# Low parts of the Strassen weight blocks: one GpSimd operation of 1024 columns in place of two of 512

**Profile.** The page is one execution under the profiler, slowest core; times in us unless marked ns, Lnnn a source line. Parts: engine busy times, 40 slices in busy tenths (PEclk is TensorE's granted clock), DMA queues, the critical chain, the costliest instruction groups (busy, mean ns, idle before and its releaser), DMA issues. The chain is left out here.

```text
span 1543.0 us, 28367 instructions
## 1 busy us (share of the span) xinstructions
PE 1512.9 (98%) x11754; PEld 1475.8 (96%) x11754; DVE 1147.5 (74%) x1877; ACT 682.2 (44%) x1140; POOL 634.6 (41%) x410
## 2 busy tenths in 40 slices
PE   8999999999999999999999999999999999999998
PEld 7999999999999999999999999999999999999998
DVE  6348678675784778888896897773675798899896
ACT  5323333334542355445445534662443355545553
POOL 0233313314323446666564343101333376667641
PEclk9999999999999999999999999999999999999999
DMA  9454334213233335433534122001221222322222
GB/s 329 163 180 156 110 105 142 93 53 122 74 119 111 123 123 178 137 124 124 168 120 148 35 83 62 28 1 55 83 82 55 69 76 76 96 82 70 82 83 83
DMA packets 123168, 162.20 MB, mean 105 GB/s; under 512 B 4640, under 2 KB 87584, under 8 KB 123040
## 3 DMA queue, kind: packets, MB, share of 16 engines
q1 hardware_dynamic: 121808, 159.34, 32.1%
q10 hardware_dynamic: 1232, 1.05, 0.2%
HBM read 156.44 MB, written 3.93 MB: 104 GB/s over the span
## 5 line engine op out<-in xcount | busy, mean ns | idle before, releaser
L2033 POOL TENSOR_TENSOR wL<-raw,wH 128x512 fp32r<-128x512 f32 x188 | 303.1, 1638 | 648.0 <-ACT wH L1463 510.0
L1171 PE MATMUL ps<-fx,wH 128*128 128x320 f32 x1120 | 247.9, 310 | 0.8 <-DVE held L2622 0.4
L747 PE MATMUL ps<-hH,wH 128*128 128x320 f32 x704 | 221.1, 314 | 2.0 <-DVE hL L2119 1.3
L747 PE MATMUL ps<-hH,wL 128*128 128x320 f32 x704 | 217.5, 309 | 0.0
L747 PE MATMUL ps<-hL,wH 128*128 128x320 f32 x704 | 217.5, 309 | 0.0
L2033 POOL TENSOR_TENSOR wL<-raw_high,wH 128x512 fp32r<-128x512 f32 x100 | 141.0, 1436 | 128.3 <-ACT wH L1463 114.3
L1171 PEld LDWEIGHTS ps<-fx,wH 128*128 128x128 f32 x1120 | 186.7, 188 | 3.4 <-issue 2.8
L1171 PE MATMUL ps<-fx,wL 128*128 128x320 f32 x560 | 172.9, 309 | 0.0
L747 PE MATMUL ps<-wH,hH 128*128 128x256 f32 x560 | 162.1, 289 | 2.4 <-POOL wL L2033 1.1
L747 PE MATMUL ps<-wL,hH 128*128 128x256 f32 x560 | 158.3, 283 | 0.0
L747 PE MATMUL ps<-wH,hL 128*128 128x256 f32 x560 | 158.3, 283 | 0.0
(11 more groups left out here) (301 smaller groups left out, 3841.7 us busy)
## 6 DMA issues: line engine op xcount, KB each, us to landing
ada<-in_ada_w SPq DMA_DIRECT2D x40, 1024.0 KB, 5.8
raw<-in_mlp_w SPq DMA_DIRECT2D x64, 512.0 KB, 3.8
raw_high<-in_mlp_w SPq DMA_DIRECT2D x64, 512.0 KB, 3.8
raw<-in_even_w_in SPq DMA_DIRECT2D x28, 512.0 KB, 6.0
pre_w<-in_ada_w SPq DMA_DIRECT2D x16, 512.0 KB, 8.8
raw<-in_odd_w_qkv SPq DMA_DIRECT2D x10, 512.0 KB, 3.7
raw<-in_even_w_out SPq DMA_DIRECT2D x8, 512.0 KB, 3.5
raw<-in_odd_w_o SPq DMA_DIRECT2D x6, 512.0 KB, 3.5
```

The source lines that it names most:

```text
L747: last = nc.tensor.matmul(ps[:, bank, 0:width], a_, b_, start=(k == 0 and p_ == 0), stop=(k == nk - 1 and p_ == 2))
L1171: last = nc.tensor.matmul(ps[:, bank, 0:HALF], a_, b_, start=(opens and k == 0 and p_ == 0), stop=(k == nk - 1 and p_ == 2), skip_group_ch ...
L2033: last = nc.gpsimd.tensor_tensor(wL[:, at % 4, cs], source(key)[:, cs], wH[:, at % 4, cs].bitcast(F32), ALU.subtract)
```

**Timings so far.**

- time, median of 3 (lowest to highest): 1545.82 us (1545.58 to 1546.28)
- span of the profiled execution: 1543.0 us
- TensorE busy: 1512.9 us (98%)
- VectorE busy: 1147.5 us (74%)
- ScalarE busy: 682.2 us (44%)
- GpSimd busy: 634.6 us (41%), 410 instructions
- granted TensorE clock, mean: 0.998 of full speed
- VectorE busy from 1290 to 1400 us (second layer's Strassen cycles): 97.44 of 110 us
- TensorE waiting for GpSimd's `wL` from 530 to 840 us (first layer's cycles): none among its waits

**Reference program.**

```python
D_MODEL = 1024
D_FF = 4 * D_MODEL
...
        h = rmsnorm(x, norm_g[layer, 1]) * (1 + sc2) + sh2
        x = x + g2 * (jnp.square(jax.nn.relu(h @ mlp_w1[layer])) @ mlp_w2[layer])
```

**Change tried.**

`lo(key)` is GpSimd's function for the low part of one block. Before, it makes each block in two operations of 512 columns. After, the `p` and `q` blocks (106 of the 196 blocks that GpSimd makes: 36 `p`, 70 `q`) are made in one operation of 1024 columns; the other blocks keep their two. What is waited for, the order of the blocks and the signal at the end of each stay as they were.

```diff
                 at = BLOCK_AT[key]
                 pool.wait_ge(wh_done, at + 1)
-                for c0 in (0, 512):
-                    cs = slice(c0, c0 + 512)
+                w_ = 1024 if key[0] in ("p", "q") else 512
+                for c0 in range(0, 1024, w_):
+                    cs = slice(c0, c0 + w_)
                     last = nc.gpsimd.tensor_tensor(wL[:, at % 4, cs], source(key)[:, cs], wH[:, at % 4, cs].bitcast(F32),
                                                    ALU.subtract)
                     if key == (T_MLP0, 0) and c0 == 0:
```

**Forecast.** TensorE (98% busy) was taken to bound the kernel; 5 x 0.8 (second layer) + 5 x 0.1 (first layer) - 1 (T3's earlier end) = +3.5 us gave 1549.3 us, range 1543.2 to 1554.5.

**Outcome.**

| | before | after |
|---|---|---|
| time, median (lowest to highest) | 1545.7 us (1545.1 to 1546.28) | 1565.37 us (1564.62 to 1567.94) |
| span of the profiled execution | 1543.0 us | 1563.5 us |
| VectorE busy | 1147.5 us | 1202.7 us |
| GpSimd busy, instructions | 634.6 us, 410 | 572.1 us, 304 |
| from GpSimd's first T2 block to its last, first layer | 272.8 us | 282.8 us |

A forecast was written before the change was run, and what follows sets the result against it.

The forecast's parts named there:

- That the engines exclude each other, operation by operation: VectorE against GpSimd: after the change VectorE waits up to 2.36 us in place of 1.28, GpSimd once in place of twice.
- One row of the prediction: Timeline row: VectorE's subtraction begun at 1375.28 takes 2.29 us, ending 1.1 us after GpSimd's supposed first half, ended at 1376.45.
- The fixed part saved, 0.2 us a block: GpSimd's merged blocks: one fixed part less each; second layer's T2 ready 0.2 us earlier, T3 0.4 us.
- the 1.8 us that the prediction gave for the saved fixed parts: Second layer's T2 and T3 products: earlier readiness by the fixed parts alone, 4 x 0.4 + 0.2 = 1.8 us.
- The path: Second layer's cycles: VectorE's delays pile up, T2's sum ends 1 to 3 us later, more than TensorE's 1.5 us wait can hide.
- 0.1 us a cycle in the first layer: First layer's five cycles: no such TensorE waits, more TensorE work and some slack, so a loss of 0.1 us each.
- 0.8 us a cycle in the second layer: Second layer's five cycles: T2's later sum costs about 0.8 us each, from following one cycle through.
- The way to the other side: VectorE's waits grow only where it has slack, GpSimd's blocks come earlier: 1543.0 us; faster by over 0.2% given chance 0.14.

**Why the prediction was wrong.**

The main cause of the measured +19.7 us (1545.7 to 1565.37 us): GpSimd and VectorE exclude each other for the length of one operation, and with operations of 2.41 us in place of 1.28 us VectorE, which the Strassen cycles nearly fill, is held so much longer beside the `q` blocks (those of the MLP's second matrix) that its slack in each cycle is used up; TensorE then waits for VectorE, which brings the operands of the `q` products and takes the products out of PSUM. With the `q` blocks alone in one operation the kernel took 1567.9 us; with only the blocks T1 and B22 of each seven `q` blocks put back to two operations, 20 of the 106, it took 1545.57 us. Over both layers' cycles VectorE was held 131.7 us in place of 78.0 us, though fewer of its operations met GpSimd (84 in place of 107).

- **That the engines exclude each other, operation by operation, and that this decides: right.** With GpSimd operations of 256, 512 and 1024 columns, the columns in all being equal, VectorE's sum for the operand of the B22 product (640 columns, 0.81 us undisturbed) took 1.37, 1.92 and 3.02 us. The Trainium skill, "SBUF — State Buffer", section "Who interferes with whom", says that a VectorE instruction with two SBUF inputs contends with a GpSimd instruction that reads SBUF, and that the shared ports are an exclusive lock. The traces agree: a subtraction of VectorE begun at 1394.10 us ended 1.08 us after GpSimd's operation had ended at 1396.25, while VectorE's sums with one input in PSUM (`held<-ps,held`, a product taken out) kept their 0.47 to 0.49 us beside GpSimd. One row of the prediction was misread: what ended at 1376.5 us was the second half of GpSimd's block T2, and not a first half; it held VectorE all the same.
- **The fixed part saved, 0.2 us a block: about right.** 2 x 1.28 us became 2.41 us, 0.15 us saved. The gain on the path was underrated, as GpSimd also waits for VectorE once in place of twice: the two `p` blocks T2 and T3, back to back, took 6.7 us in place of 7.9. With only the `p` blocks in one operation the kernel took 1541.86 us, 3.7 us less than before, against the 1.8 us that the prediction gave for the saved fixed parts; TensorE's waits for GpSimd fell from 6.9 to 1.7 us.
- **The path, that VectorE's delay reaches TensorE through the sum T2 and GpSimd's `p` blocks: wrong.** In the changed kernel TensorE's waits before the `p` products T2 and T3 shrank, by 6.4 us in all. It lost about 25 us before four `q` products, counted from the starts of its matmuls in both traces: 6.0 us before T2, 3.1 before T4, 9.5 before B22 and 6.6 before B21, and 1.6 us before the `p` product B22. There it waited for VectorE's operands and for products still in PSUM, and the prediction, which named delayed operands, gave these waits no price. The predicted path is seen only where the `q` blocks are long and the `p` blocks in halves: there TensorE lost 6.2 us before the `p` products T2 and T3.
- **"0.1 us a cycle in the first layer", since TensorE has more work and some slack there: wrong, the term that was furthest off.** The first layer lost 10.0 us in five cycles, 2.0 us each. No wait of TensorE for GpSimd before the change was read as slack; but the slack that counts was VectorE's, and it was about the same in both layers: before the change VectorE waited, ahead of making the operands of the `q` products (`fq`, `u`), 13.5 us in the first layer's cycles and 12.1 us in the second's. In the changed kernel VectorE was held in the first layer's cycles 61.0 us in place of 33.1.
- **"0.8 us a cycle in the second layer": wrong in size, 11.1 us over five cycles, 2.2 us each.** One cycle was followed from the old timeline, with the long operations put in, and multiplied by five. That takes VectorE to start each cycle as it did before. It doesn't: before, it waited for TensorE nine times, 8.5 us, ahead of its first sums (`fq`) of the second layer's cycles, that is, it had caught up; after, that wait is gone.

The waits of VectorE from 1200 to 1495 us (total us, times, longest), first before:

```profile
DVE wL L2531 <- ACT wH L1481: 13.2, 7, 2.6
DVE fq L2582 <- PE ps L1171: 8.5, 9, 1.0
DVE xT L2069 <- PE ps L747: 4.6, 4, 1.2
DVE u L2599 <- ACT fq L1790: 3.6, 5, 0.7
```

and after:

```profile
DVE wL L2532 <- ACT wH L1481: 8.8, 7, 2.6
DVE t_first L2567 <- DMA raw_high<-in_mlp_w: 4.5, 4, 2.2
DVE xT L2070 <- PE ps L747: 3.4, 3, 1.2
```

Its waits before `fq` and `u`, 12.1 us, are gone. They are gone in the second layer also with the `p` blocks and the other `q` blocks in one operation and T1 and B22 in halves, and that kernel still took 1545.57 us, 3.7 us above the kernel with the `p` blocks alone. From there the holds cost nearly their full length: T1 in one operation made VectorE's sum beside it 1.1 us longer in each of ten cycles, and the kernel 10.6 us slower; B22 in one operation made the next sum 1.1 us longer, and the kernel another 9.2 us. Other holds moved with them (all together grew from 91.2 to 118.1 and then 131.7 us), so this match is a reading of the traces and not shown by itself.

With only T1 and B22 in one operation the same two sums were held as long, but the kernel lost only 4.3 us. Two things differ. TensorE lost 10.2 us before the `q` products, in place of the 20 us that these blocks add there when the others are long: part of the holds was still hidden. And TensorE, late by then, waited 5.9 us less for GpSimd before the `p` products T2 and T3; with the `p` blocks long, those waits are mostly gone already and can hide little. So the costs of the two groups don't simply add: 23.5 us together above the kernel with the `p` blocks alone (1565.37 - 1541.86), against 4.3 and 3.7 us apart.

- **The way to the other side, that VectorE's waits grow only where it has reserve and that GpSimd's earlier end wins: true for the `p` blocks alone** (1541.86 us), not for the `q` blocks (with these alone 1567.9 us).

Not settled: how much each of the other five `q` blocks of a cycle brings by itself. In the second layer the low part of the first `q` operand (2.63 us in place of 1.52) and the sum after it (2.62 in place of 1.34) are held longer beside the `q` blocks T2 and T3, and TensorE's 6.0 us before the `q` product T2 come behind them; neither was tried alone. The 6.6 us before the last `q` product, B21, stand behind a subtraction of VectorE (2.93 us in place of 1.84) held by GpSimd's first `p` block of the next cycle, so the `p` blocks have a part in the loss once VectorE is late; with the `p` blocks alone in one operation it was 2.1 us.

**What to carry to other kernels.**

Where GpSimd and VectorE both work on SBUF operands, expect a hold of VectorE of up to one GpSimd operation (here up to 2.2 us beside operations of 2.41). Merge GpSimd's operations only where VectorE has reserve behind them or where TensorE waits for the merged result, and keep them short beside VectorE's operations that make the next operand or stand ahead of those that free PSUM; here the same merge was worth -3.7 us on 36 blocks and +22.3 us on 70. To price it, follow the engine that is held, in all stages where it applies, to the next thing that the bottleneck engine takes from it, and count the reserve on that stretch, and not the waits of the bottleneck engine alone. As these traces read, holds cost little until the reserve was used up, and then nearly their full length. A wait of the bottleneck engine that is there already hides as much delay as it is long, so a change tried alone can look cheaper than it is beside another that removes that wait.

**What was not expected of the hardware.**

GpSimd's operations wait for VectorE as well: a block of 1024 columns takes 2.41 us alone but 3.35 to 3.37 us when it meets one VectorE operation of 1.21 us. Cut into four operations of 256 columns (0.73 us each undisturbed) a block gives way more than once: the first `p` block of the second layer's Strassen cycles took 3.64 us in one operation, 5.04 in two and 6.57 in four. Yet with four operations the kernel's time, 1546.5 us, did not differ from that with two (ratio 1.0007, 0.9997 to 1.0016), though VectorE was held 34 us less: TensorE's starts before the `q` products moved by 0.4 us in all.
